# Small matmuls of the identity in TensorE's waits at the normed borders and after the output projections

### What is the reference?

```python
# first block, two layers: mixer (mlstm and s5, then hgrn2) and swiglu
h = rmsnorm(x, norm_g[layer, 0])
mix = mixer(h)                                   # ends in a projection 1024 -> 1024
x = x + rmsnorm(mix, norm_g[layer, 1])           # border 1, 3
h = rmsnorm(x, norm_g[layer, 2])
x = x + rmsnorm(swiglu(h, w1, w3, w2), norm_g[layer, 3])   # border 2, 4
# second block, two layers: attention beside a spatial gate, then a convolved swiglu
h = rms_norm(x, attn_norm_g[i])
merged = concatenate([rms_norm(attn_o, attn_out_g[i]), rms_norm(sg_o, sg_out_g[i])])
x = x + merged @ w_o[i]                          # the output projection
h = depthwise_conv(rms_norm(x, ffn_norm_g[i]) @ w_up[i], conv_w[i], conv_b[i])
gate, up = split(h, 2)
x = x + (silu(gate) * up) @ w_down[i]
```

### What does the change do?

A helper `spin` issues matmuls of the identity by itself, 128x128 in plain fp32, into a bank that the next real matmul overwrites. Three stand ahead of the wait for the inverse in `sums`, eight ahead of the group at the four normed borders, and eight at the end of `merge`, into bank 7, after a wait that this bank is free. `gated(1)` and `conv_ffn` pass none to `enter`. Nothing reads what they write.

```diff
+            def spin(out, times):
+
+                for _ in range(times):
+                    nc.tensor.matmul(out[:, 0:P], ident, ident, start=True, stop=True)
+
-            def open_group(hi, lo, highs=None):
+            def open_group(hi, lo, highs=None, spins=0):
...
                 at["bank"] += GROUP
+                spin(outs[0], spins)
...
-                part = open_group(hi, lo, highs)
+                part = open_group(hi, lo, highs, spins=spins)
...
-            def enter(last_square):
+            def enter(last_square, spins=0):
 
-                group(h_hi, h_lo, before=(KD - 1, add_sum), highs=h_high)
+                group(h_hi, h_lo, before=(KD - 1, add_sum), highs=h_high, spins=spins)
...
-            def spread_inverse():
+            def spread_inverse(spins=0):
 
                 out = take(5)
+                spin(out, spins)
                 pe.wait_ge(inv_ready, n(inv_ready))
...
             def sums(squares):
                 add_sum()
                 add_square(squares[:, KD - 1])
-                spread_inverse()
+                spread_inverse(3)
...
             def ffn(i):
-                enter(sq_in[:, KD - 1])
+                enter(sq_in[:, KD - 1], 8)
...
-                enter(sq_in[:, KD - 1])
+                enter(sq_in[:, KD - 1], 8)
...
             def gated(i):
-                enter(tmp[:, (KD - 1) % 4] if i else sq_in[:, KD - 1])
+                enter(*((tmp[:, (KD - 1) % 4], 0) if i else (sq_in[:, KD - 1], 8)))
...
                 at["slab"] += KD
                 at["bank"] += KD
+                pe.wait_ge(bank_free[7], n.now(bank_free[7]) + 1)
+                spin(bank[7], 8)
```

More of the change, by code:

```diff
@@ L701, in open_group, with group @@
                 return part
-            def group(hi, lo, order=range(KD), between=None, before=None, highs=None):
-                part = open_group(hi, lo, highs)
+            def group(hi, lo, order=range(KD), between=None, before=None, highs=None, spins=0):
+                part = open_group(hi, lo, highs, spins=spins)
                 for j, k in enumerate(order):
```

### What does the profiler show before the change?

The page is one execution under the profiler, slowest core; times in us unless marked ns, Lnnn a source line. Parts: engine busy times, 40 slices in busy tenths (PEclk is TensorE's granted clock), DMA queues, the critical chain, the costliest instruction groups (busy, mean ns, idle before and its releaser), DMA issues.

```text
span 2548.9 us, 33196 instructions
## 1 busy us (share of the span) xinstructions
PE 2434.8 (96%) x11659; PEld 1971.2 (77%) x11659; DVE 1482.4 (58%) x2175; ACT 1078.3 (42%) x1411; POOL 159.4 (6%) x156
## 2 busy tenths in 40 slices
PE   8987999999989998999999989999999989999999
PEld 6755778888778877888887767788888767788887
DVE  7855465442367754544425586687732676687732
ACT  5333343342356554433324373454422464455421
POOL 1010110000010002000002011000001011000000
PEclk9887899999999999999999899999999999999999
DMA  7311123333322212333333201233333211233331
GB/s 170 83 50 34 51 82 99 92 94 99 95 58 74 80 52 66 115 92 97 91 99 99 70 21 52 83 105 99 93 93 110 83 34 42 77 109 94 95 99 62
DMA packets 400935, 209.78 MB, mean 82 GB/s; under 512 B 18083, under 2 KB 397623, under 8 KB 400855
## 3 DMA queue, kind: packets, MB, share of 16 engines
q1 hardware_dynamic: 397111, 199.65, 27.2%
q0 software_dynamic: 3408, 9.02, 1.4%
q10 hardware_dynamic: 336, 0.05, 0.0%
HBM read 204.49 MB, written 4.19 MB: 82 GB/s over the span
## 4 chain that ended last, share of the span: by engine, by line
PE 87%; DVE 6%; ACT 3%; issue 2%; DVEq 1%; DMA 0%; ACTq 0%; SPq 0%
PE bank L657 68%; PE bank L693 4%; PE bank L1202 2%; PE bank L697 2%; DVEq L1763 1%; DVE w_lo L1734 1%; DVE small L2487 1%; ACT w_hi L1276 1%; PE bank L1178 1%; PE bank L1153 1%; PE bank L1074 1%; PE bank L900 1%; PE bank L939 0%; PE bank L835 0%; PE bank L723 0%
## 5 line engine op out<-in xcount | busy, mean ns | idle before, releaser
L1734 DVE TENSOR_TENSOR w_lo<-w_raw,w_hi 128x1024 fp32r<-128x1024 f32 x380 | 475.6, 1252 | 629.2 <-ACT w_hi L1276 623.6
L657 PE MATMUL bank<-h_hi,w_hi 128*128 128x512 f32 x1864 | 737.2, 396 | 4.2 <-DVEq L1763 3.9
L657 PE MATMUL bank<-h_lo,w_hi 128*128 128x512 f32 x1864 | 727.0, 390 | 0.0
L657 PE MATMUL bank<-h_hi,w_lo 128*128 128x512 f32 x1864 | 726.9, 390 | 0.0
L1276 ACT ACTIVATE w_hi<-w_raw 128x1024 fp32r<-128x1024 f32 x380 | 401.7, 1058 | 666.5 <-PE bank L657 649.7
L657 PEld LDWEIGHTS bank<-h_hi,w_hi 128*128 128x128 f32 x1864 | 351.2, 188 | 82.3 <-issue 9.2
L657 PEld LDWEIGHTS bank<-h_hi,w_lo 128*128 128x128 f32 x1864 | 351.1, 188 | 74.5 <-issue 3.2
L657 PEld LDWEIGHTS bank<-h_lo,w_hi 128*128 128x128 f32 x1864 | 350.7, 188 | 74.0
L657 PE MATMUL bank<-hid_hi,w_hi 128*128 128x512 f32 x704 | 273.9, 389 | 0.0
L657 PE MATMUL bank<-hid_hi,w_lo 128*128 128x512 f32 x704 | 273.9, 389 | 0.0
L657 PE MATMUL bank<-hid_lo,w_hi 128*128 128x512 f32 x704 | 273.9, 389 | 0.0
(11 more groups left out here) (454 smaller groups left out, 2851.6 us busy)
## 6 DMA issues: line engine op xcount, KB each, us to landing
w_raw<-in_ffn_w SPq DMA_DIRECT2D x120, 512.0 KB, 3.8
w_raw<-in_w_up SPq DMA_DIRECT2D x88, 512.0 KB, 3.8
w_raw<-in_c_w_in SPq DMA_DIRECT2D x32, 512.0 KB, 4.1
w_raw<-in_w_down SPq DMA_DIRECT2D x32, 512.0 KB, 3.9
w_raw<-in_w_in SPq DMA_DIRECT2D x28, 512.0 KB, 3.8
w_raw<-in_w_o SPq DMA_DIRECT2D x16, 512.0 KB, 3.9
w_raw<-in_ab_w_in SPq DMA_DIRECT2D x12, 512.0 KB, 6.9
w_raw<-in_ffn_w SPq DMA_DIRECT2D x16, 384.0 KB, 3.3
```

The source lines that it names most:

```text
L657: mm = nc.tensor.matmul(out[:], w[:, s, k], v[:, kt], start=(kt == 0 and w is w_hi and v is hi), stop=(kt == sum(slabs) - 1 and v is lo))
L1734: nc.vector.tensor_tensor(w_lo[:, s], w_raw[:, s], w_hi[:, s].bitcast(F32), ALU.subtract).then_inc(lo_done, 1)
```

### How fast was the old version?

| what | before |
|---|---|
| median of 3 runs (lowest, highest) | 2554.01 us (2550.05, 2554.66) |
| profiled execution, its span | 2550.76 us, 2548.9 us |
| mean granted TensorE clock | 0.972 |
| TensorE matmul busy | 2434.8 us (96%) |
| VectorE, ScalarE busy | 1482.4 us (58%), 1078.3 us (42%) |
| chain that ended last | PE 87%, DVE 6%, ACT 3% |
| waits before L744 (`spread_inverse`) for the inverse | 10.7 us in 8 |
| waits before L693 (the group) for `h_hi` | 9.9 us in 4 |
| waits before L693 put down to issue | 5.7 us in 2 |

### Did it help?

About level: a run takes 0.37% less time than it did.

The changed kernel takes 2540.22 us (median of 6 runs, 2538.49 to 2544.35); the kernel before, run six times in all beside it, takes 2550.17 us (2548.53 to 2554.66). The ratio is 0.9963 with a 95% interval of 0.9953 to 0.9973: 0.37% faster, or 9.95 us between the medians. The profiled execution took 2541.68 us.

What follows compares the result with a forecast made beforehand. TensorE was taken to set the pace, computing 96% of the span; 7.5 us at four borders plus 3.4 us behind two projections made at most 10.9 us, cut to 9 us: 2545 us, range 2541 to 2552.

Steps and rivals of the forecast that it cites:

- The main cause: At normed borders and after output projections, TensorE's granted clock falls in the wait and stays low as the next group begins.
- The floor under the borders: At border 1, 2.3 us of full-speed work is lost, about 1.9 recoverable, as VectorE and ScalarE deliver h tile by tile.
- The borders' term: At the four normed borders, about 1.9 us can be recovered at each, 7.5 us in all.
- the adverse case of the forecast: At four borders the clock falls anyway; eight half-speed matmuls delay groups 0.6 us each: 2556 us; slower 0.04, within 0.2% 0.26.
- behind the output projections all of the lost work was to come back: After both output projections, 1.7 us lost each counts fully because tiles of h lie ready: 3.4 us.
- The added matmuls: In the waits, near 0.2 us each at full clock, eight some 1.7 us; cost nothing, ending before the data comes.
- The 1.9 us taken off for a border whose clock falls all the same: Allowance at the borders: the most is 10.9 us, some is taken off, and 9 us expected.
- the time it starts from: Whole kernel: the 2554.01 us median of three earlier runs, from which a 9 us gain was forecast to give 2545 us.

### Why the gain came near the forecast and the time missed its range

The forecast was a gain of 9 us and 2545 us, with a range from 2541 to 2552. The gain came out at 9.95 us between medians, 0.37% (6.9 to 12.0 us by the interval); the time, 2540.22 us, lies 0.8 us below the range.

**The main cause held.** The kernel is faster because TensorE keeps its full clock, or gets it back sooner, where it used to begin the next group of products at half of it. The number that shows it: with the same 60 matmuls in the same waits, but one column of the identity in each instead of 128, their 16 records still took 1.84 us instead of 1.95 behind the output projection, the clock fell again (0.72 over the 6 us that follow, where with 128 columns, put behind the projections alone, it was 1.00 over 5.3 us), and the kernel took 0.9992 of the time before, against 0.9963 with 128 columns. Instructions that merely fill the wait bring nothing. Chance would not sort the traces like this: in the six the clock held behind all six projections with 128 columns, and fell behind both with one column and all four with none; at the borders it held at five of the twelve with 128 columns, and at none of the other twelve. The mean granted clock was 0.977 to 0.979 in all six executions of the change, 0.972 to 0.974 in all eleven with one column, and 0.971 to 0.975 in 21 of the kernel before. The page "TensorE: Matmul & The Clock Gate" of the Trainium skill says in Part 1, The HAM clock gate, that activity releases the throttle and that the clock has the two levels 1.2 and 2.4 GHz. The traces agree on the levels: stretches of 0.50 and 1.00 are all that was granted, and the values between are windows across a change.

**The floor under the borders held.** A border is where a branch is normed and added to x, and the next group multiplies the eight tiles of h as they come. The forecast did not count all of the half-clock time as gain, since VectorE and ScalarE deliver h tile by tile; it took 1.9 us a border from how late TensorE came to the last tile. At border 1 of the kernel before, which begins at 318.83 us, the last tile of `h_hi` was ready at 339.98, 21.15 us in, and TensorE came to the columns of the squares that stand ahead of it 23.05 us in. At border 2 after the change, which begins at 687.56 us, the clock held and the last tile was written here:

```profile
707.93 0.72 ACT L1491 ACTIVATE h_hi<-x,par 128x512 fp32r<-128x512 f32 x1 [0.89 <-DVE x L1814]
```

It was ready 21.09 us in, and TensorE was there 21.19 us in. The tiles come no earlier; TensorE is merely no longer late. Where the clock held throughout, border 1 went from 23.05 to 21.19 us (matmuls at the borders alone), so 1.86 us. The same page of the Trainium skill, in its section HAM oscillation, prices a throttled stretch at half its length. The kernel before was granted 0.59 over 2.4 us and 0.50 over 4.6 us at border 1, which by that rule would give 2.4 x 0.41 + 4.6 x 0.50 = 3.3 us as an estimate; the measured 1.86 us decides. In the 2.4 us TensorE computed nothing, and the tiles of h set the floor.

**The borders' term was a little too large.** 7.5 us were forecast for the four and 6.28 measured: 1.59, 2.07, 1.50 and 1.12 us. Taking all four down to the 21.18 us of a border with the clock held would have given 7.0 us; the forecast had read one border and counted it four times, and borders 3 and 4 were shorter than border 1 to begin with. The other 0.8 us are borders 1 and 4, where the clock still fell: at border 1 under the eight added matmuls, at border 4 just before them. There the eight took 3.38 and 2.95 us instead of 1.95, and at border 1 the group began 0.66 us after its data was ready. That is the adverse case of the forecast in part; it cost tenths of a microsecond, not the border's gain.

**A second step that failed: behind the output projections all of the lost work was to come back.** The forecast took 1.7 us each, 3.4 together, because there "the tiles of h already lie ready". Measured are 0.92 and 1.39 us, 2.31 together, and 2.33 with the matmuls there alone. The tiles of h were ready, but not the weights. The group begins with three slabs of weights, and behind either projection VectorE splits off the low part `w_lo` of the third slab only once the group has begun. Behind the first projection, after the change:

```profile
1581.22 0.47 PE L699 MATMUL bank<-h_hi,w_hi 128*128 128x512 f32 x1 [1.11 <-issue]
1581.27 1.46 DVE L1743 TENSOR_TENSOR w_lo<-w_raw,w_hi 128x1024 fp32r<-128x1024 f32 x1 [0.40 <-ACT w_hi L1285]
...
1582.78 0.50 PE L699 MATMUL bank<-h_hi,w_hi 128*128 128x512 f32 x1 [0.39 <-DVE w_lo L1743]
```

Before:

```profile
1589.67 1.46 DVE L1734 TENSOR_TENSOR w_lo<-w_raw,w_hi 128x1024 fp32r<-128x1024 f32 x1 [0.39 <-ACT w_hi L1276]
...
1591.47 0.63 PE L693 MATMUL bank<-h_hi,w_hi 128*128 128x512 f32 x1
```

At half clock TensorE came to the third slab at 1591.47 us, 0.34 us after `w_lo` was done (1589.67 + 1.46 = 1591.13). At full clock it gets there early and waits. Part of the regained time turned into this wait for VectorE.

Behind the second projection that wait stood before the change too, since the clock fell only as TensorE waited:

```profile
2172.78 0.39 PE L693 MATMUL bank<-h_hi,w_lo 128*128 128x512 f32 x1
2173.57 0.79 PE L693 MATMUL bank<-h_hi,w_hi 128*128 128x512 f32 x1 [0.40 <-DVE w_lo L1734]
2174.16 0.63 PE L693 MATMUL bank<-h_hi,w_lo 128*128 128x512 f32 x1
```

So no new wait arose there. The seven matmuls from 2173.57 on took 3.14 us to the start of the eighth, and 1.73 us after the change, which is the 1.39 us but for 0.02. The forecast had read the first projection and counted it twice.

**The added matmuls were priced nearly rightly, and were not always free.** They were put at about 0.2 us each at the full clock, eight in some 1.7 us. Sixteen records took 1.95 us with their tail. That they would end before the data comes held where the clock held, and failed at border 1, by the 0.66 us above.

**The gain came near by luck in part.** The terms for the borders and the projections were too large by 1.2 and 1.1 us. The 1.9 us taken off for a border whose clock falls all the same covered most of both, though such borders cost only 0.8.

**The step that failed and put the time outside the range: the time it starts from.** The range was hung on 2554.01 us, the median of three runs, whose lowest was 2550.05. Six runs of the kernel before have their median at 2550.17 us: the start was 3.8 us too high, and it decides the miss, as a gain of 9 us from there is 2541.2 us. The spread was readable: the runs of one kernel lay 4.6 us apart. Six runs do not settle it either, as 21 later runs of the same kernel have their median at 2552.7 us. The traces show where such differences arise: stages that the change does not touch ran at different clocks, the first attention stage 203.09, 199.98 or 198.36 us in three kernels with the same code there, at a granted clock of 0.97, 0.98 and 0.99. What sets these is open; no run here holds them fixed. The sum of the touched places is 8.6 us by one trace each, so about 1.4 us of the measured 9.95 us is not attributed either; the interval, 6.9 to 12.0 us, leaves room for that.

### What carries over to other kernels?

Where TensorE waits a few microseconds for a norm or an eviction, look at the granted clock of the stretch behind the wait, and count as gain only what the next engine's tiles and the next weight slab leave uncovered; here 8.6 us came from six places, in one trace each. Read each place by itself, as the clock fell at different points of alike places. Look there too for whether a filler holds the clock, as one of one column did not, and let it end before the data comes: eight matmuls that take 1.95 us at the full clock take 3.4 us at the lower one. For a forecast of a fraction of a per cent, a median of three runs is no fixed start: take the range from the lowest to the highest run of the kernel before, here 2550.05 to 2554.66 us, and add the doubt about the gain to both ends.

### What was not expected of the hardware?

A plain fp32 matmul of one column took nearly as long as one of 128: 16 records in 1.84 us against 1.95 us. Both fill TensorE's records alike (1.91 and 2.02 us busy in windows of 2.0 and 2.1 us), and the weight loads beside them as well (1.78 and 1.79 us), and yet the clock was held behind the one and fell behind the other, at the same place of the kernel. The busy share of a profile line alone did not tell which.
